# A two-block transformer kernel on one core: part of a depthwise convolution moved from VectorE to ScalarE and GpSimd, with a new order of modulation units and new places of release

## Chip, core and metric

The kernel runs on one core of a Trainium2 chip, as one program. The metric is the device time of one execution in microseconds (us), lower is better. The engines are called PE (TensorE, matrix multiplications), DVE (VectorE), ACT (ScalarE), POOL (GpSimd) and SP (SyncE, which issues nearly all transfers from memory). They run side by side, each working through its own list in order, and meet only at semaphores: an instruction that waits holds up everything behind it on its engine.

## The reference, as far as it matters

The input is 256 tokens of width 1024. A first block runs two layers, each a mixer and then a mixture of 32 experts; a second block of two layers (feed-forward, attention, feed-forward) follows. The change is mostly in the mixer of the first block, which runs twice:

```
mod  = silu(c) @ w_ada[l] + b_ada[l]                # 6 x 1024 modulation numbers
sh1, sc1, g1, sh2, sc2, g2 = split(mod, 6)
h    = rms_norm(x) * (1 + sc1) + sh1
proj = h @ w_in[l]                                  # 1024 -> 3584
a, g, u_pool, gate_a, gate_b = parts of proj        # 512, 512, 512, 1024, 1024 wide
v    = a * sigmoid(g)
v    = depthwise causal convolution of v over 31 tokens, + conv_b
y_a  = silu(layer_norm(v)) @ w_conv_out + b_conv_out
y_b  = (causal window means of u_pool - u_pool) @ pool_w * pool_scale
x    = x + g1 * ((sigmoid(gate_a) * y_a + sigmoid(gate_b) * y_b) @ w_out[l])
```

All of it is float32. The convolution gives each of its 512 channels 31 weights of its own.

## The kernel before

**Layout.** Channels lie on the 128 partitions and tokens along them, so the 512 channels of the convolution are four groups `cv[:, c, :]` of 128 x 256. The input projection is 14 steps `i` on PE (two groups of 128 outputs each, 32 matmul records in the profile); steps 0 to 3 give `a` and its gate, 4 and 5 the pooling input, 6 to 13 the branch gates.

**The ring.** Large weights come through four buffers of 3 MB in SBUF, the ring. Every load is a unit with a number; unit n lies in slot n mod 4. In a mixer the numbers are: 3, 6, 7, 10, 11 for the five loads of `w_in` (`WIN_1`, three steps each, unit 10 for steps 9 to 11), 4, 5, 8, 9, 12 for the loads `u` = 3 to 7 of the modulation weights (`ADA_1`), 14 for the convolution's output and the pooling weights (`BRANCH_1`), 15 and 18 for `w_out` (`OUT_1`), 13, 16 and 17 for modulation weights of the next layer (`AHEAD_1`). SP sends them in a list written out by hand. Before it sends a unit it waits (`acquire`) until the unit that lay in that slot before was released. The list of a mixer runs: units 3, 4, 5, 6, 7, 8, 9, then four small loads of the router's weights, then 10, 11, 14, 12, 15, 13, 16, 18, 17, and then the experts. A compute engine waits for a unit in `wait_landed`; its first two thirds and the last have a semaphore each.

**Modulation units.** `ada_unit` on DVE multiplies a modulation unit with the condition: eight dependent steps of 128 x 768 into one of two `acc` buffers, and then it releases the unit's slot. PE sums `acc` over partitions (`ada_sum`, called by `ada_later`), DVE adds the bias (`mod1`). From its third unit on, `ada_unit` first waits until PE has summed the unit two places earlier, which used the same `acc`: `ada_unit` of `u` = 7 waits for the third `ada_sum`, the one of `u` = 5, which PE runs after projection step 13.

**Convolution.** `conv(c)` on DVE is one multiply and 30 dependent multiply-adds of 128 x 256, each reading the padded input `vpad` shifted by one token. `glu(pair)` makes two groups of that input, from the sigmoid that ACT evicts after steps 1 and 3. DVE's list was: units 3 and 4, `glu(0)`, `conv(0)`, `glu(1)`, `conv(1)`, `mod1` of 3 and 4, `conv(2)`, `conv(3)`; then a wait for the token sums (`S.ln1`), the layer norm's mean, unit 5, a wait for the root (`S.lnd`), the layer norm's scale, unit 6, `yb` (eight instructions), `mod1` of 5 and 6, unit 7, `ya` (eight).

**PE's list.** Steps 0 to 13, with `ada_later(3)` after step 2, `ada_later(4)` after 3, the four sums over `cv` after 11, and those over its squares after 12; then `ada_later(5)`, the pooling product (L1207), `ada_later(6)`, the product y_a (needs two `yb` for its first quarter), `ada_later(7)`, the product with `w_out`. After the last use of a unit PE waits for its own last matmul and then releases the slot. POOL makes the window means between the evictions of steps 4 and 5 and the pooling product.

Of the kernel before, what the change touches and what calls it, by code (L numbers as in the profile page):

```python
# [17 lines left out]
F32 = mybir.dt.float32  # L18
F32R = mybir.dt.float32r
ALU = mybir.AluOpType  # L20
# [117 lines left out]
MIXER = ("vec_t ada_acc ada_sum ada_mod ada_part sq sum std rstd hn h proj ev v conv ln1 lnc lnq ln2 lnd lnz lns "  # L138
# [15 lines left out]
def build(nc, a, out, scratch):  # L154
    with ExitStack() as ctx:
# [15 lines left out]
        act = sb("act", [P, 2, 2, T])  # L171
        bias = sb("bias", [P, NH, T])
# [530 lines left out]
        def _(pe):  # L703
# [433 lines left out]
            for l in range(L):  # L1137
# [13 lines left out]
                for i in range(14):  # L1151
# [28 lines left out]
                    if g == 2 or i == 13:  # L1180
                        pe.wait_ge(S.proj, i + 1)
                        release(pe, unit)
                    if i == 2:
                        ada_later(3, 5, 1)
                    elif i == 3:
                        ada_later(4, 4, 1)
                    elif i == 11:

                        for c in range(KC):
                            pe.wait_ge(S.conv, c + 1)  # L1190
                            last = mm(ps[:, 6, 0:T], ones[:], cv[:, c, :], start=(c == 0), stop=(c == KC - 1))
# [28 lines left out]
                pe.wait_ge(S.ya_t, 4)  # L1220
                release(pe, BRANCH_1)
                ada_later(7, 4, units_in(6))
                pe.wait_ge(S.mix, 4)
                for j in range(4):
# [3 lines left out]
                    for c in range(2):  # L1228
                        last = project(ps[:, j, c * T:(c + 1) * T],
                                       lambda k: w3(unit)[:, j % 3, k, c * P:(c + 1) * P], lambda k: ga[:, k, :])  # L1230
                    last.then_inc(S.o_t, 1)
                    if j >= 2:
                        pe.wait_ge(S.o_t, j + 1)
                        release(pe, unit)
# [74 lines left out]
            for l in range(L):  # L1309
                A = attention[l]  # L1310
                for f in range(2):
# [99 lines left out]
                    pe.wait_ge(A.mm, 1)  # L1411
                    release(pe, M0)
# [118 lines left out]
                    pe.wait_ge(A.wused, PAIR_AT[M1, 1] + 2)  # L1531
                    release(pe, M1)
# [13 lines left out]
                    pe.wait_ge(A.wused, LOCAL_AT)  # L1546
                    release(pe, M2)
# [33 lines left out]
        def _(eng):  # L1581
# [7 lines left out]

            def squares(src, ready=None, first=0):  # L1590

                for k in range(KD):
                    if ready is not None:
                        eng.wait_ge(ready, first + k)
                    square(k, src(k))
# [132 lines left out]
            for l in range(L):  # L1728
# [13 lines left out]
                shift(0, 0, 3)  # L1742
                for pair in range(2):
                    eng.wait_ge(S.proj, 2 + 2 * pair)
                    act_(sg[:, 2 * pair:2 * pair + 2, :], ps[:, 1 + 2 * pair, :].rearrange("p (c t) -> p c t", c=2),
                         ACT.Sigmoid).then_inc(S.ev, 1)
                for pair in range(2):
# [1268 lines left out]
```

## Time and profile before

| What | Value |
|---|---|
| Runs shown | 2015.21, 2016.56, 2021.18 us; median 2016.56 |
| The profiled execution's own time | 2018.86 us, of which the span of its instructions is 2017.0 us |
| PE busy | 1937.6 us (96%) |
| DVE busy | 1289.5 us (64%) |
| ACT busy | 735.5 us (36%) |
| POOL busy | 70.3 us (3%) |
| Granted TensorE clock, mean | 0.976 of 2.4 GHz |
| DMA | 546.99 MB, mean 271 GB/s |

How to read it: a busy share is the time in which an engine had an instruction running, over the whole span, and so an average over stages with different limits. What a wait costs is seen only in its own stage. The profile's times count from the start of the span; the mixer of the first layer lies at 43 to 235 us, that of the second at 496 to 685 us.

### The profile page before, as it was taken

Reading aid. Unit: us, or ns where it says so; the run is one execution under the profiler, and the core shown is the slowest. Engines: PE = TensorE matmul, PEld = TensorE weight load, DVE = VectorE, ACT = ScalarE, POOL = GpSimd, SP = SyncE. Lnnn points to the kernel's source line nnn. Section 1 sums busy time; section 2 is a strip of 40 time slices with the busy share of each in tenths; the row PEclk is TensorE's granted clock in tenths of the full one; section 3 lists DMA queues with packets and bytes.
Section 4 is the critical chain, followed back from the end, with each engine's and each line's share of the span. In section 5 each row is a group of like instructions: output and inputs, shape, how many; then the busy total and the mean of one; then the engine's idle time right before and its main releaser. Section 6 shows DMA issues by size and latency. Waiting matters only on the chain.

```text
span 2017.0 us, 29866 instructions
## 1 busy us (share of the span) xinstructions
PE 1937.6 (96%) x11691; PEld 1547.6 (77%) x11691; DVE 1289.5 (64%) x2018; ACT 735.5 (36%) x1248; POOL 70.3 (3%) x111
## 2 busy tenths in 40 slices
PE   7999899998999899998999999999999999999998
PEld 7888645555888645545999887899989998878887
DVE  5999423435998324335788757666668887575555
ACT  2021222223021222224433556544464436555445
POOL 0101000000201000000000002000000000110000
PEclk6999799999999799999999999999999999999999
DMA  9859899997858799998599842677638996526651
GB/s 352 306 167 326 320 414 406 406 419 272 290 177 314 312 408 402 418 413 300 209 328 349 272 126 84 231 247 254 216 126 292 327 349 158 147 75 205 202 189 40
DMA packets 266958, 546.99 MB, mean 271 GB/s; under 512 B 31042, under 2 KB 187212, under 8 KB 242252
## 3 DMA queue, kind: packets, MB, share of 16 engines
q1 hardware_dynamic: 266828, 545.19, 74.7%
q8 instruction: 89, 1.46, 0.3%
q14 instruction: 41, 0.34, 0.1%
HBM read 544.08 MB, written 4.22 MB: 272 GB/s over the span
## 4 chain that ended last, share of the span: by engine, by line
PE 70%; DVE 18%; issue 4%; ACT 4%; SPq 2%; DMA 1%; POOL 1%; DVEq 0%; ACTq 0%; POOLq 0%
PE ps L859 11%; PE ps L783 10%; PE ps L709 8%; DVE acc L2083 6%; PE ps L960 6%; PE ps L740 4%; PE ps L742 4%; PE ps L741 4%; PE ps L811 3%; PE ps L770 3%; DVE arena L2217 3%; DVE wsp L2138 2%; PE ps L772 2%; PE ps L926 2%; SPq L444 2%
## 5 line engine op out<-in xcount | busy, mean ns | idle before, releaser
L2138 DVE TENSOR_TENSOR wsp<-ring,wsp 128x1024 fp32r<-128x1024 f32 x264 | 321.5, 1223 | 173.6 <-ACT wsp L1625 166.8
L1625 ACT ACTIVATE wsp<-ring 128x1024 fp32r<-128x1024 f32 x264 | 277.9, 1056 | 322.7 <-PE ps L742 196.1
L740 PE MATMUL ps<-hsp,wsp 128*128 128x256 f32 x1120 | 319.6, 285 | 5.0 <-DVE hsp L2613 3.0
L741 PE MATMUL ps<-hsp,wsp 128*128 128x256 f32 x1120 | 316.9, 283 | 0.0
L742 PE MATMUL ps<-hsp,wsp 128*128 128x256 f32 x1120 | 316.8, 283 | 0.0
L709 PE MATMUL ps<-arena,ring 128*128 128x256 f32 x1280 | 283.0, 381 | 4.1 <-PE ps L709 2.7
L709 PEld LDWEIGHTS ps<-arena,ring 128*128 128x128 f32 x1280 | 242.8, 191 | 39.0 <-issue 5.0
L783 PE MATMUL ps<-wsp,asp 128*128 128x512 f32 x1056 | 255.4, 394 | 1.6 <-DVE wsp L2138 0.2
L859 PE MATMUL ps<-ring,hpick 128*64 128x512 f32 x1024 | 230.5, 603 | 8.1 <-issue 8.1
L783 PEld LDWEIGHTS ps<-wsp,asp 128*128 128x128 f32 x1056 | 194.1, 188 | 50.1 <-DVE wsp L2138 9.7
L740 PEld LDWEIGHTS ps<-hsp,wsp 128*128 128x128 f32 x1120 | 214.8, 192 | 7.7 <-DVE wsp L2138 3.6
L741 PEld LDWEIGHTS ps<-hsp,wsp 128*128 128x128 f32 x1120 | 214.9, 192 | 0.3
L742 PEld LDWEIGHTS ps<-hsp,wsp 128*128 128x128 f32 x1120 | 214.9, 192 | 0.0
L2083 DVE SCALAR_TENSOR_TENSOR acc<-ring,cvec,acc 128x768 f32<-128x768 f32 x196 | 199.6, 1018 | 10.2 <-DVE wsp L2138 3.6
L859 PEld LDWEIGHTS ps<-ring,hpick 128*64 128x64 f32 x1024 | 75.0, 140 | 156.1 <-issue 156.1
L2474 DVE TENSOR_REDUCE rt<-ps 64x1 f32<-64x2 f32 x64 | 10.1, 158 | 205.5 <-PE ps L886 204.4
L2217 DVE SCALAR_TENSOR_TENSOR arena<-arena,vec 128x256 f32<-128x256 f32 x240 | 127.3, 530 | 8.6
L2411 DVE SCALAR_TENSOR_TENSOR x<-ps,mod,x 128x256 f32<-128x256 f32 x240 | 100.0, 478 | 49.4 <-PE ps L927 48.0
L960 PE MATMUL ps<-ring,turned_e 128*64 128x512 f32 x512 | 116.9, 598 | 0.5 <-DVE y_low L2466 0.5
L770 PE MATMUL ps<-hsp,wsp 128*128 128x512 f32 x288 | 102.0, 398 | 0.0
L1689 ACT ACTIVATE silu_e<-ps 128x256 f32<-128x256 f32 x32 | 12.3, 383 | 216.3 <-PE ps L859 216.3
L2466 DVE TENSOR_TENSOR y_low<-ps,y_high 128x512 fp32r<-128x512 f32 x60 | 41.5, 692 | 65.2 <-ACT y_high L1682 65.2
(280 smaller groups left out, 2778.3 us busy)
## 6 DMA issues: line engine op xcount, KB each, us to landing
ring<-in_w_expert_gate_dram SPq DMA_DIRECT2D x64, 1024.0 KB, 8.8
ring<-in_w_expert_up_dram SPq DMA_DIRECT2D x64, 1024.0 KB, 11.1
ring<-in_w_expert_down_dram SPq DMA_DIRECT2D x64, 1024.0 KB, 10.3
ring<-in_ada_w_dram SPq DMA_DIRECT2D x48, 1152.0 KB, 9.3
ring<-in_ffn_w_gate_dram SPq DMA_DIRECT2D x44, 1024.0 KB, 11.8
ring<-in_ffn_w_up_dram SPq DMA_DIRECT2D x44, 1024.0 KB, 13.9
ring<-in_ffn_w_down_dram SPq DMA_DIRECT2D x44, 1024.0 KB, 5.2
ring<-in_w_ada_dram SPq DMA_DIRECT2D x32, 1152.0 KB, 12.0
```

The source lines that it names most:

```text
L709: last = mm(dst, wk(k), rhs(k), start=(k == 0), stop=(k == n - 1))
L740: mm(dst, hi, v_hi, start=start, stop=False, skip_group_check=True)
L741: mm(dst, hi, v_lo, start=False, stop=False, skip_group_check=True)
L742: return mm(dst, lo, v_hi, start=False, stop=stop, skip_group_check=True)
L770: mm(ps[:, 2 * g + c, :], hi[:, g, k % 2, cols], hsp[:, :, k, :], start=(k == 0), stop=False)
L783: last = mm(yps(hf, dh), tok, w[:, wide_cols(dh)], start=start, stop=(final and c == 1 and tok is t_lo), skip_group_check=True)
L859: last = mm(ps[halves(t), i % 2, :], hpick[:, m % 2, k, i % 2 * P + CAP * t:i % 2 * P + CAP * (t + 1)], w3(unit)[:, 0:2, k, :], start=(k = ...
L960: last = mm(ps[halves(t), 4 + dh, :], turned_e[:, i % 2, c, halves(t)], wdown(unit)[:, c, wide_cols(dh)], start=(c == 0), stop=(c == 1))
L1625: act_(split_part(at % SPLITS, 0, n), piece(unit, n), ACT.Identity).then_inc(S.whi, 1)
L2083: last = v_.scalar_tensor_tensor(acc[:, slot, :], w[:, k, :], cond[:, k:k + 1], acc[:, slot, :], ALU.mult, ALU.add)
L2138: v_.tensor_tensor(split_part(at % SPLITS, 1, n), piece(unit, n), split_part(at % SPLITS, 0, n, F32), ALU.subtract).then_inc(S.wlo, 1)
L2217: last = v_.scalar_tensor_tensor(cv[:, c, :], vpad[:, c, j:j + T], vB[:, j * KC + c:j * KC + c + 1], cv[:, c, :], ALU.mult, ALU.add)
```

## The change

**Convolution.** `conv(3)` leaves DVE. ACT multiplies the fourth group's input with each of the 31 weights (`weigh_taps`, one activation of 128 x 256 each, in 15 pairs and a single one), two or three pairs after its evictions of steps 4 to 10. POOL adds the pairs up: 15 additions (14 of 128 x 512, one of 128 x 256) and a last one of 128 x 256 into `cv[:, 3, :]`, for which PE now waits with `S.conv_3`. On POOL's list they stand ahead of the window means.

**Modulation units on DVE.** Unit `u` = 4 moves from before `glu(0)` to after `conv(1)`; units 5, 6 and 7 each move forward, 5 to before the wait for `S.ln1`, 6 and the first half of 7 to before the wait for `S.lnd`, the second half of 7 to before `yb`. PE's `ada_later(4)` moves from after step 3 to after step 8. SP's list is not changed.

**Release.** PE no longer waits for its own matmuls to release slots; ACT releases them where it waits for the same results anyway. This is also done for three units of the attention in the second block. PE's wait for all four `mix` additions becomes four waits, spread over the first product.

```diff
@@ block.tensor
                     last.then_inc(S.proj, 1)
-                    if g == 2 or i == 13:
-                        pe.wait_ge(S.proj, i + 1)
-                        release(pe, unit)
                     if i == 2:
                         ada_later(3, 5, 1)
-                    elif i == 3:
+                    elif i == 8:
                         ada_later(4, 4, 1)
                     elif i == 11:
                         for c in range(KC):
-                            pe.wait_ge(S.conv, c + 1)
+                            if c < KC - 1:
+                                pe.wait_ge(S.conv, c + 1)
+                            else:
+                                pe.wait_ge(S.conv_3, 1)
...
-                pe.wait_ge(S.ya_t, 4)
-                release(pe, BRANCH_1)
                 ada_later(7, 4, units_in(6))
-                pe.wait_ge(S.mix, 4)
+                def mixed(k):
+                    if j == 0 and c == 0 and k % 2 == 0:
+                        pe.wait_ge(S.mix, k // 2 + 1)
+                    return ga[:, k, :]
...
-                    if j >= 2:
-                        pe.wait_ge(S.o_t, j + 1)
-                        release(pe, unit)
...
-                    pe.wait_ge(A.mm, 1)
-                    release(pe, M0)
-                    pe.wait_ge(A.wused, PAIR_AT[M1, 1] + 2)
-                    release(pe, M1)
-                    pe.wait_ge(A.wused, LOCAL_AT)
-                    release(pe, M2)
@@ block.scalar
+                def weigh_taps(*pairs):
+                    for m in pairs:
+                        if m == 0:
+                            eng.wait_ge(S.v, 2)
+                        elif m >= 4:
+                            eng.wait_ge(S.tap_add, m - 3)
+                        for n in range(min(2, TAPS - 2 * m)):
+                            j = 2 * m + n
+                            last = act_(tap_pair(m)[:, n, :], vpad[:, KC - 1, j:j + T], ACT.Identity,
+                                        scale=vB[:, j * KC + KC - 1:j * KC + KC],
+                                        bias=row(vA, ROWS_1, "conv_b", KC - 1) if j == 0 else 0.0)
+                        last.then_inc(S.tap, 1)
                 for pair in range(2):
                     eng.wait_ge(S.proj, 5 + pair)
+                    if pair:
+                        release(eng, WIN_1[1])
...
+                    weigh_taps(2 * pair, 2 * pair + 1)
                 for i in range(6, 14):
                     eng.wait_ge(S.proj, i + 1)
+                    if i in (8, 11, 13):
+                        release(eng, WIN_1[(8, 11, 13).index(i) + 2])
...
+                    if i < 9:
+                        weigh_taps(2 * i - 8, 2 * i - 7)
+                    elif i < 11:
+                        weigh_taps(*range(3 * i - 17, 3 * i - 14))
@@ block.vector
                 ada1(3)
-                ada1(4)
                 glu(0)
                 conv(0)
                 glu(1)
                 conv(1)
+                ada1(4)
+                conv(2)
                 mod1(3, 5)
                 mod1(4, 4)
-                conv(2)
-                conv(3)
+                ada1(5)
                 eng.wait_ge(S.ln1, 1)
...
-                ada1(5)
+                ada1(6)
+                ada1(7, 0, 4)
                 eng.wait_ge(S.lnd, 1)
...
-                ada1(6)
+                ada1(7, 4, KD)
...
                 mod1(5, 5)
                 mod1(6, 4)
-                ada1(7)
...
@@ block.gpsimd
+                for m in range(1, TAPS // 2 + 1):
+                    eng.wait_ge(S.tap, m + 1)
+                    if m > 1:
+                        eng.wait_ge(S.tap_add, m - 1)
+                    n = min(2, TAPS - 2 * m)
+                    g_.tensor_tensor(taps[:, 0:n, :], taps[:, 0:n, :], tap_pair(m)[:, 0:n, :], ALU.add
+                                     ).then_inc(S.tap_add, 1)
+                eng.wait_ge(S.tap_add, TAPS // 2)
+                g_.tensor_tensor(cv[:, KC - 1, :], taps[:, 0, :], taps[:, 1, :], ALU.add).then_inc(S.conv_3, 1)
                 eng.wait_ge(S.ev, 4)
```

## Rows read from the trace of the kernel before

**Rows 1.** The page, the chain that ended last, share of the span by engine.

```profile
PE 70%; DVE 18%; issue 4%; ACT 4%; SPq 2%; DMA 1%; POOL 1%; DVEq 0%; ACTq 0%; POOLq 0%
```

**Rows 2.** Waits of PE, 66 to 208 us: total us, times, longest us.

```profile
PE ps L709 <- PE ps L709: 1.4, 3, 0.5
PE ps L726 <- PE ps L709: 1.4, 3, 0.5
PE ps L1191 <- DVE arena L2217: 0.9, 1, 0.9
PE ps L709 <- POOL arena L2943: 0.7, 1, 0.7
```

**Rows 3.** Timeline of PE, first mixer: start, us, ..., [idle before <-releaser].

```profile
113.44 20.96 PE L709 MATMUL ps<-arena,ring 128*128 128x256 f32 x96 [0.45 <-PE ps L709]
...
146.32 7.07 PE L709 MATMUL ps<-arena,ring 128*128 128x256 f32 x32
153.84 1.47 PE L726 MATMUL ps<-ones,acc 128*128 128x1 f32 x12 [0.45 <-PE ps L709]
...
160.21 14.06 PE L709 MATMUL ps<-arena,ring 128*128 128x256 f32 x64
```

**Rows 4.** Timeline of SP, first mixer: start and length of DMA issues.

```profile
73.14 8.38 SPq L444 DMA_DIRECT2D ring<-in_w_ada_dram  x6
...
96.45 20.37 SPq L444 DMA_DIRECT2D ring<-in_w_in_dram  x6
...
147.53 1.71 SPq L444 DMA_DIRECT2D ring<-in_w_ada_dram  x3
```

**Rows 5.** Timeline of ACT, first mixer.

```profile
42.88 3.30 ACT L1613 ACTIVATE arena<-arena,mod 128x256 f32<-128x256 f32 x8 [25.49 <-DVE arena L2132]
60.62 0.60 ACT L1745 ACTIVATE arena<-ps 128x512 f32<-128x512 f32 x1 [14.44 <-PE ps L709]
```

**Rows 6.** Timeline of DVE, first mixer.

```profile
65.13 0.69 DVE L2207 TENSOR_TENSOR arena<-arena,ps 128x512 f32<-128x512 f32 x1 [0.24 <-DVE acc L2083]
...
66.30 15.59 DVE L2217 SCALAR_TENSOR_TENSOR arena<-arena,vec 128x256 f32<-128x256 f32 x30
...
82.97 22.07 DVE L2217 SCALAR_TENSOR_TENSOR arena<-arena,vec 128x256 f32<-128x256 f32 x30
...
147.53 1.75 DVE L2239 RECIPROCAL std<-std 128x256 f32<-128x256 f32 x1 [0.24 <-DVE acc L2083]
...
151.31 7.42 DVE L2083 SCALAR_TENSOR_TENSOR acc<-ring,cvec,acc 128x768 f32<-128x768 f32 x7
158.97 3.23 DVE L2245 SCALAR_TENSOR_TENSOR arena<-ps,vec,arena 128x256 f32<-128x256 f32 x8 [0.24 <-PE ps L1207]
...
175.75 8.30 DVE L2083 SCALAR_TENSOR_TENSOR acc<-ring,cnext,acc 128x768 f32<-128x768 f32 x7
```

**Rows 7.** Timeline of POOL, 105 to 180 us.

```profile
171.52 5.31 POOL L2943 TENSOR_TENSOR arena<-arena 128x512 f32<-128x512 f32 x4 [67.79 <-DVE arena L2254]
```

**Rows 8.** DMA issues at 78.75, 148.87, 96.45, 96.87 us; last: us to landing.

```profile
ring<-in_w_ada_dram SPq DMA_DIRECT2D x1, 768.0 KB, 17.4
ring<-in_w_ada_dram SPq DMA_DIRECT2D x1, 768.0 KB, 9.4
ring<-in_w_in_dram SPq DMA_DIRECT2D x1, 1024.0 KB, 7.4
ring<-in_w_in_dram SPq DMA_DIRECT2D x1, 1024.0 KB, 10.0
```

**Rows 9.** The chain that ended last, in order of time: start, us, what.

```profile
235.20 4.33 issue
239.54 9.36 PE ps L859 x32
252.62 7.02 PE ps L859 x32
...
564.65 20.97 PE ps L709 x96
```

More of the change, by code:

```diff
@@ L136 @@
 SMALL_1, SMALL_2 = 4, 5
-MIXER = ("vec_t ada_acc ada_sum ada_mod ada_part sq sum std rstd hn h proj ev v conv ln1 lnc lnq ln2 lnd lnz lns "
+MIXER = ("vec_t ada_acc ada_sum ada_mod ada_part sq sum std rstd hn h proj ev v conv tap tap_add conv_3 ln1 lnc lnq ln2 lnd lnz lns "
          "upad pooled yb_t yb ya_t ya mix o_t xm").split()
@@ L171, in build, with tap_pair @@
         act = sb("act", [P, 2, 2, T])
+        taps = nc.alloc_sbuf_tensor_at("taps", [P, 8, T], F32, offset=silu_at)
+        def tap_pair(m):
+            at = 2 + (m - 1) % 3 * 2 if m else 0
+            return taps[:, at:at + 2, :]
         bias = sb("bias", [P, NH, T])
@@ L1229, in _ @@
                         last = project(ps[:, j, c * T:(c + 1) * T],
-                                       lambda k: w3(unit)[:, j % 3, k, c * P:(c + 1) * P], lambda k: ga[:, k, :])
+                                       lambda k: w3(unit)[:, j % 3, k, c * P:(c + 1) * P], mixed)
                     last.then_inc(S.o_t, 1)
-                    if j >= 2:
-                        pe.wait_ge(S.o_t, j + 1)
-                        release(pe, unit)
                     if j == 1:
@@ L1588, in square @@
                 act_(tA[:, k, :], src, ACT.Square).then_inc(S.sq, 1)
[L1590 to L1595, printed above, removed]
             def root(n, bank):
@@ L1742, in _, with used @@
                 shift(0, 0, 3)
+                def used(s, count, unit):
+                    eng.wait_ge(s, count)
+                    release(eng, unit)
                 for pair in range(2):
@@ L1746, in _ @@
                          ACT.Sigmoid).then_inc(S.ev, 1)
+                    if pair == 0:
+                        used(S.proj, 3, WIN_1[0])
+                def weigh_taps(*pairs):
[10 more added lines that the diff above has]
+                        last.then_inc(S.tap, 1)
                 for pair in range(2):
                     eng.wait_ge(S.proj, 5 + pair)
+                    if pair:
+                        release(eng, WIN_1[1])
                     eng.wait_ge(S.upad, 1)
@@ L1773, in _ @@
                 table(ACT.Sqrt)
-                squares(xk, S.xm, 1)
+                used(S.ya_t, 4, BRANCH_1)
+                for k in range(KD):
+                    if k == 4:
+                        used(S.o_t, 3, OUT_1[0])
+                    elif k == 6:
+                        used(S.o_t, 4, OUT_1[1])
+                    eng.wait_ge(S.xm, k + 1)
+                    square(k, xk(k))
                 root(1, bank=6)
@@ L1970, in evict @@
                             eng.wait_ge(A.mm, 1)
+                            release(eng, M0)
                         else:
                             eng.wait_ge(A.wused, 4 if n < 2 else 2 * n)
+                        if n == 5:
+                            release(eng, M1)
                         for c in range(1 if name == "k" else 2):
@@ L2040, in _ @@
                     hi_mix(19)
+                    release(eng, M2)
                     softmax(5)
@@ L2187, in _, with ada1 @@
             for l in range(L):
-                def ada1(u):
-                    ada_unit(0, l, ADA_1[u], u - AHEAD, (u - AHEAD) % 2, cvec)
+                def ada1(u, k0=0, k1=KD):
+                    ada_unit(0, l, ADA_1[u], u - AHEAD, (u - AHEAD) % 2, cvec, 0, k0, k1)
                 def mod1(u, bank):
```

## Prediction

> **What bounds the kernel now.** I read the chain of the page first: PE holds 70% of it and DVE 18% [rows 1]. So I went to the mixer, where the change lies, and to PE's waits there. The reader is to see how small they are: from 66 to 208 us PE stops three times 0.5 us before the next product (L709) and three times before a modulation sum (L726), each time for its own last matmul, because it releases a slot; 0.9 us for the last convolution group and 0.7 us for the fourth `mix` addition [rows 2]. That is the whole prize: 4.4 us of a stretch of 142. Then I read the lists of the engines that PE depends on: SP's issues [rows 4], the first evictions [rows 5], DVE's list [rows 6], GpSimd's additions [rows 7], and the time from an issue to its landing [rows 8]. In the mixer DVE works without a pause, and each of its long stretches ends just ahead of PE's need: little on its list can be moved back without PE feeling it.
>
> **The parts, one by one.**
>
> *PE's release waits and the spread wait for `mix`.* Of the six 0.5 us waits, three lie ahead of step 9 and count only if nothing later sets step 9 (below). The one after step 13 goes into the chain below. The two after y_a and after the third `w_out` quarter are gained: 1.0 us. The 0.7 us at `mix` is gained too, since the sum of unit 7 (1.47 us [rows 3]) now runs while the last addition ends. At the convolution 0.9 us are gained in the first mixer and the 0.3 us of step 11's release in both. So I take 2.9 us for the first mixer and 2.0 for the second. The attention's three releases: 0 to 0.5 us each by [rows 2], six in all, 0 to 3; I take 1.0, a third, because no row shows them on the chain. ACT's releases come where it waits for the same matmuls, so no load starts later by them.
>
> *Weighing on ACT.* A 128 x 256 activation took 3.30 / 8 = 0.41 us [rows 5]; four after each of steps 4 to 8 are 1.7 us in a step that takes 20.96 / 3 = 7.0 us of PE [rows 3]. Hidden. The last five (2.1 us) come after step 10, three additions and the last one follow (each 5.31 / 4 = 1.33 us or less [rows 7], 4.7 us in all): `conv_3` is there some 7 us after step 10, and PE needs it after step 11 and three sums. Hidden; without that cover it costs 1 us.
>
> *Additions on GpSimd.* They read SBUF while DVE's multiply-adds read two operands from it. The only rows of such a meeting: seven steps of a unit took 8.30 us beside one 128 x 512 addition against 7.42 without [rows 6, 7], 0.88 us for each addition; and the window means made `conv(1)` 22.07 us instead of 15.59 [rows 6]. So 14 whole and two half additions cost DVE about 13.2 us per mixer, of the 16 us that `conv(3)` gave back.
>
> *Unit 4 behind `conv(1)`: the part that decides.* The unit of `u` = 4 lies in slot 1, and so does unit 9. Before, DVE was done with it 0.24 us ahead of the `glu` at 65.13, at 64.9, and SP passed unit 9 without a wait within its issues from 73.14 on [rows 4, 6]. Now it is released when `conv(1)` and the unit itself are done. ACT ends the first sigmoid at 61.2 [rows 5]; from the start of `glu(0)` to the second step of `conv(1)` DVE took 82.97 - 65.13 = 17.8 us, the 30 steps 15.59, a unit 7.42 and a first step of some 0.65 [rows 6]: 61.3 + 17.8 + 15.6 + 8.1 = 102.8. By then steps 4 to 7 have been evicted (step 9 began at 113.44 and steps are 7.0 us apart, so step 4 ended near 84.5; a sum and a wait less ahead of it, it now ends near 82.5), and seven additions have met DVE: 7 x 0.88 = 6.2, so the release comes at 109.0. Until then SP stands at unit 9, and behind it on its list stand the router's loads and unit 10, the weights of steps 9 to 11. From there the rows give: three issues of a modulation unit take 1.7 us, the last lands 9.4 us after its issue [rows 4, 8], 10.7 after the first. Before, unit 9's last piece landed at 78.75 + 17.4 = 96.2, and the second piece of unit 10, with the router's loads between them, at 96.87 + 10.0 = 106.9 [rows 8], again 10.7 later. So step 9 can start at 109.0 + 21.4 = 130.4. It started at 113.44 [rows 3], when its weights had been there for 6.6 us: 17.0 us lost. Its bounds: with no loss by the additions the release comes at 102.8, and with the router's loads free the two pieces follow the unit 3.0 us apart (0.4 + 10.0 - 7.4 [rows 8]), so 102.8 + 10.7 + 6.0 = 119.5, 6.1 us lost; with whole additions lost (7 x 1.33) 133.5, 20.1 us.
>
> *Restart of PE.* Behind a pause of 4.3 us, 32 matmuls took 9.36 us, the next such 32 took 7.02 [rows 9]: 2.3 us for a restart at a lower clock. I take that after a long pause; bounds 0 and 3.5.
>
> *Unit 7 ahead of the scale of the layer norm.* Its `ada_unit` waits for the third modulation sum, which PE runs only after step 13, and the root, the scale, the second half of unit 7 and `yb` stand behind it on DVE; y_a waits for two `yb`. Let E be step 13's end (146.32 + 7.07 = 153.4). Before, y_a began at 160.21 [rows 3], E + 6.8. Now: sum E + 1.5 (its 0.5 us release wait gone), 0.24 for the semaphore; reciprocal, scale and a first step 151.31 - 147.53 = 3.8, seven steps 7.42, a semaphore 0.24 and two `yb` 0.8 [rows 6]: E + 14.0. 7.1 us lost per mixer, whatever the transfers do, and another restart of 2.3. Ahead of it DVE has unit 6 with the window means now beside it (8.1 + 6.5 us) against some 16 us of steps 12 and 13 and the sums between them on PE: covered by 1 or 2 us.
>
> *A rule against the change.* The row gives 0.88 us for an addition that meets DVE [rows 6, 7]. The Trainium skill, SBUF — State Buffer, section "Who interferes with whom", has a VectorE instruction with two SBUF inputs and a GpSimd instruction that reads SBUF exclude each other, the later one blocked to the end of the earlier. By the row the release is at 109.0; by that rule, every addition lost whole, it would be near 112. The trace agrees that a DVE step waits beside an addition, and shows less than the whole of it lost.
>
> **The sum.** First mixer 17.0 + 2.3 + 7.1 + 2.3 - 2.9 = +25.8. The second runs the same list with step 9 at 564.65 [rows 9] instead of 113.44, everything 451.2 later: 17.0 + 2.3 + 7.1 + 2.3 - 2.0 = +26.7. Second block -1.0. Together +51.5, on the profiled execution's 2018.86: 2070.4. That execution was 2.3 above the median of the runs shown, so the forecast is 2068.
>
> **The rivals.** (a) *The slot wait is shorter*: the additions cost DVE nothing and unit 10 lands close behind unit 9. 6.1 instead of 17.0 per mixer, so 2068 - 21.8 = 2046. For it: half of the additions' time may fall into pauses. Against it: the 22.07 us stretch.
>
> (b) *Every addition blocks DVE whole*: 7 x (1.33 - 0.88) = 3.1 us more per mixer, 2074. This is what the skill's rule would do here. For it: GpSimd's stretches repeat without a pause, so a step in between rarely gets through; against it the one row of 0.88.
>
> (c) *Unit 10 is not late*: if SP reached unit 10 by 89, step 9 would start near 112 as PE asks for it. Then only the chain behind unit 7 is left: three release waits more (-1.5) and no 17.0 + 2.3: 2068 - 2 x 20.8 = 2026. Against it: even alone on DVE, unit 4 ends no sooner than 102.8.
>
> (d) *Faster: PE's own waits were the bound and both of DVE's moves are covered.* It decides if the release comes before 89 and the third sum before `lnd`; then all waits of [rows 2] are won, 2068 - 2 x (20.8 + 9.4) = 2008. Against it: the third sum stands behind step 13 in PE's list, and both waits are in the order of the lists, not in durations.
>
> **How the numbers follow.** Forecast 0.64, (a) 0.14, (b) 0.12, (c) 0.05, (d) 0.04, none of these 0.01. The forecast's own bounds, restarts of 0 to 3.5 us and landings a few us to either side, give 2056 to 2080; reaching to (a) and (b) with their own spread gives 2042 to 2084. A measurement of this kernel tells about 0.3% (6 us) from no change. All but (d) lie beyond it on the slow side, (c) by a little: slower 0.94, same 0.02, faster 0.04.
>
> **What would show it.** In the changed kernel's profile: SP without an issue from about 76 to 109 us and 451 us later; PE idle 15 to 20 us ahead of step 9, ended by the landing of `w_in`; DVE's steps lengthened where GpSimd adds; a DVE pause ahead of unit 7 ended by PE's sum (L726), and PE idle 6 to 8 us ahead of y_a, ended by `yb`; a lower granted clock behind both pauses. The prediction is wrong if unit 9's issue doesn't wait for DVE, if unit 4 on DVE ends before 95 us, or if PE reaches y_a 7 us after step 13 as before.

## The result, and the profile after

The changed kernel took 2061.53 us (median; 2060.32 to 2061.99), the kernel before 2015.88 us beside it: 1.022 of before, 95% interval 1.0201 to 1.0238, so 2.2% slower. The forecast was 2068 us. The profiled execution's span is 2060.1 us, 43.1 more than before.

First the page: in the chain that ended last, the shares by engine. Against [rows 1] DVE has lost two points, and DMA has three where it had one.

```profile
PE 71%; DVE 16%; issue 4%; ACT 4%; DMA 3%; SPq 2%; DVEq 0%; POOL 0%; ACTq 0%
```

Then PE's waits in the first mixer, 60 to 208 us (total, times, longest). The small waits of [rows 2] are all gone, and two large ones stand in their place.

```profile
PE ps L715 <- DMA ring<-in_w_in_dram: 19.5, 1, 19.5
PE ps L715 <- DVE arena L2277: 7.7, 1, 7.7
```

The timeline of PE, beside [rows 3]. Step 9 starts at 130.69 instead of 113.44, and its row, steps 9 to 11, takes 1.6 us longer. Step 13 ends at 163.44 + 7.07 = 170.5; y_a starts 13.7 us later (6.8 before) and takes 2.1 us longer. The last two rows are the sums of the next norm and the first product of the experts.

```profile
130.69 22.56 PE L715 MATMUL ps<-arena,ring 128*128 128x256 f32 x96 [19.48 <-DMA ring<-in_w_in_dram]
...
163.44 7.07 PE L715 MATMUL ps<-arena,ring 128*128 128x256 f32 x32
170.35 1.40 PE L732 MATMUL ps<-ones,acc 128*128 128x1 f32 x12
...
184.20 16.18 PE L715 MATMUL ps<-arena,ring 128*128 128x256 f32 x64 [7.67 <-DVE arena L2277]
...
230.53 3.62 PE L725 MATMUL ps<-arena,ones 128*128 128x256 f32 x16
...
262.57 7.99 PE L865 MATMUL ps<-ring,hpick 128*64 128x512 f32 x26 [4.39 <-issue]
```

Why the weights of step 9 are late: SP's waits between 70 and 150 us show a single one, for DVE, ahead of unit 9.

```profile
SPq L446 <- DVEq L397: 33.7, 1, 33.7
```

In SP's timeline, beside [rows 4], the six issues of units 8 and 9, 8.38 us long before, span 37.52 us for it, and unit 10 (`in_w_in_dram`) is issued from 120.25 instead of 96.45.

```profile
72.74 37.52 SPq L450 DMA_DIRECT2D ring<-in_w_ada_dram  x6
...
120.25 11.93 SPq L450 DMA_DIRECT2D ring<-in_w_in_dram  x6
```

What DVE does in that time, beside [rows 6]: its timeline. It idles 4.27 us ahead of `glu(0)`, where unit 4 stood before. The 30 steps of `conv(1)` take 18.25 us, against 15.59 without company on GpSimd (`conv(0)` in [rows 6]; `conv(1)` itself took 22.07 there, beside the window means), and seven steps of unit 4 take 10.98 instead of 7.42. Unit 4 is done, and slot 1 free, 0.25 us ahead of the row at 108.85. Further down DVE idles 4.16 us for PE's third modulation sum ahead of unit 7, and four of unit 7's steps stand ahead of the scale, four ahead of `yb` (L2277).

```profile
60.96 0.69 DVE L2238 TENSOR_TENSOR arena<-arena,ps 128x512 f32<-128x512 f32 x1 [4.27 <-ACT arena L1741]
...
78.80 18.25 DVE L2248 SCALAR_TENSOR_TENSOR arena<-arena,vec 128x256 f32<-128x256 f32 x30
...
97.61 10.98 DVE L2114 SCALAR_TENSOR_TENSOR acc<-ring,cvec,acc 128x768 f32<-128x768 f32 x7
108.85 0.41 DVE L2244 TENSOR_SCALAR arena<-arena,vec 128x256 f32<-128x256 f32 x1 [0.25 <-DVE acc L2114]
...
171.86 0.62 DVE L2111 TENSOR_SCALAR acc<-ring,cvec 128x768 f32<-128x768 f32 x1 [4.16 <-PE ps L732]
...
178.69 4.25 DVE L2114 SCALAR_TENSOR_TENSOR acc<-ring,cvec,acc 128x768 f32<-128x768 f32 x4
183.18 3.23 DVE L2277 SCALAR_TENSOR_TENSOR arena<-ps,vec,arena 128x256 f32<-128x256 f32 x8 [0.24 <-DVE acc L2114]
```

GpSimd's additions, from its timeline: 1.36 to 2.0 us each, by the means of the rows. Three fall into `conv(1)`, four into unit 4.

```profile
84.75 1.38 POOL L2960 TENSOR_TENSOR taps<-taps 128x512 f32<-128x512 f32 x1 [41.02 <-ACT taps L1754]
90.92 2.72 POOL L2960 TENSOR_TENSOR taps<-taps 128x512 f32<-128x512 f32 x2 [4.78 <-ACT taps L1754]
97.67 4.03 POOL L2960 TENSOR_TENSOR taps<-taps 128x512 f32<-128x512 f32 x2 [4.03 <-ACT taps L1754]
104.58 3.21 POOL L2960 TENSOR_TENSOR taps<-taps 128x512 f32<-128x512 f32 x2 [2.88 <-ACT taps L1754]
```

Last the busy times by stretch (length, then busy time of PE, PEld, DVE, ACT and POOL, the granted clock, DMA share, GB/s). From 113.5 to 133.8, in the pause ahead of step 9 and its first three microseconds, the granted clock is 0.50, so 1.2 GHz, and again from 178.5 to 188.4, around the start of y_a; between the two it is full.

```profile
113.50:133.80 20.30, 3.11 (x7) 2.52 (x8) 19.16 (x34) 0.00 (x0) 0.89 (x1) 0.50 0.88 281
134.00:178.00 44.00, 42.54 (x210) 37.67 (x208) 19.14 (x20) 16.47 (x30) 22.00 (x20) 1.00 0.63 218
178.50:188.40 9.90, 4.20 (x10) 3.38 (x11) 7.62 (x15) 2.86 (x5) 0.00 (x0) 0.50 1.05 388
```

**Where the time went.** For each profile I took the time from the first product of the input projection to the first product of the experts, in both layers (mixer and routing), and the rest of the span. All differences are to the kernel before.

| Kernel | ratio, 95% interval | mixer 1 | mixer 2 | rest of the span |
|---|---|---|---|---|
| before | 1 | 196.0 | 192.9 | 1628.1 |
| after | 1.022 (1.0201 to 1.0238) | 218.6 (+22.6) | 217.9 (+25.0) | 1623.6 |
| e1_unit4_first | 1.0036 (1.0023 to 1.0049) | 198.9 (+2.9) | 197.1 (+4.1) | 1624.6 |
| e2_unit7_late | 1.0122 (1.0101 to 1.0144) | 208.9 (+12.9) | 209.5 (+16.6) | 1627.6 |
| e3_both_back | 0.9933 (0.9917 to 0.995) | 189.4 (-6.6) | 186.8 (-6.1) | 1628.1 |
| e4_sp_order | 1.0075 (1.0058 to 1.0092) | 206.0 (+10.0) | 202.2 (+9.2) | 1625.6 |
| e5_unit4_alone | 1.0199 (1.0178 to 1.022) | 214.9 (+18.9) | 214.0 (+21.1) | 1627.3 |
| e6_conv_alone | 1.0032 (1.0021 to 1.0042) | 199.7 (+3.6) | 195.8 (+2.9) | 1625.2 |
| e7_release_alone | 0.9976 (0.9965 to 0.9987) | 194.8 (-1.2) | 190.7 (-2.2) | 1624.6 |
| e8_narrow_adds | 1.0163 (1.0136 to 1.0191) | 213.5 (+17.5) | 211.2 (+18.3) | 1623.5 |
| e9_unit5_split | 0.9934 (0.992 to 0.9947) | 188.7 (-7.4) | 187.2 (-5.8) | 1628.0 |
| e10_third_acc | 1.0205 (1.0183 to 1.0228) | 215.4 (+19.4) | 215.1 (+22.2) | 1623.9 |
| e11_conv_early | 0.9987 (0.9977 to 0.9997) | 196.5 (+0.5) | 192.5 (-0.4) | 1627.4 |
| e12_router_first | 1.0207 (1.0192 to 1.0223) | 214.2 (+18.2) | 213.9 (+21.0) | 1627.0 |

The rest of the span lies between 1623.5 and 1628.1 us without a clear order: kernels with the edit in the attention stand at both ends (e8 and e3), those without it between 1625.2 and 1628.1. So differences of some 4 us between two profiles there say nothing about an edit; the mixers' columns do. The column of mixer 1 has a scatter of its own: its first 16 matmuls, behind a pause of 1.7 us, took 5.0 us (e7, e10) to 6.5 us (before) until the next row began, in mixer 2 4.5 to 5.2 us. So in mixer 1 less than some 1.5 us says nothing either.

### The profile page after: what moved, and what is told of

It is laid out like the page before. It is cut to its first block, busy times and chain, and to the rows that moved or that the text cites. A ratio compares the mean times of both kernels' runs of the same rounds, so it can differ in the third digit from the quotient of the medians.

```text
span 2060.1 us, 29924 instructions
## 1 busy us (share of the span) xinstructions
PE 1936.3 (94%) x11691; PEld 1550.5 (75%) x11691; DVE 1269.7 (62%) x1956; ACT 760.7 (37%) x1310; POOL 119.6 (6%) x143
## 3 DMA queue, kind: packets, MB, share of 16 engines
HBM read 544.08 MB, written 4.22 MB: 266 GB/s over the span
## 4 chain that ended last, share of the span: by engine, by line
PE 71%; DVE 16%; issue 4%; ACT 4%; DMA 3%; SPq 2%; DVEq 0%; POOL 0%; ACTq 0%
PE ps L865 11%; PE ps L715 9%; PE ps L789 9%; PE ps L966 6%; DVE acc L2114 5%; PE ps L746 4%; PE ps L748 4%; PE ps L747 4%; PE ps L817 3%; PE ps L776 3%; DVE arena L2248 3%; DVE wsp L2169 2%; PE ps L778 2%; DMA ring<-in_ffn_w_up_dram 2%; PE ps L932 2%
## 5 line engine op out<-in xcount | busy, mean ns | idle before, releaser
L715 PE MATMUL ps<-arena,ring 128*128 128x256 f32 x1280 | 287.3, 386 | 54.6 <-DMA ring<-in_w_in_dram 39.3
L715 PEld LDWEIGHTS ps<-arena,ring 128*128 128x128 f32 x1280 | 247.4, 194 | 89.4 <-DMA ring<-in_w_in_dram 39.5
L2114 DVE SCALAR_TENSOR_TENSOR acc<-ring,cvec,acc 128x768 f32<-128x768 f32 x196 | 212.5, 1084 | 10.1 <-DVE wsp L2169 3.6
L747 PEld LDWEIGHTS ps<-hsp,wsp 128*128 128x128 f32 x1120 | 214.9, 192 | 0.3
L748 PEld LDWEIGHTS ps<-hsp,wsp 128*128 128x128 f32 x1120 | 214.9, 192 | 0.0
L2248 DVE SCALAR_TENSOR_TENSOR arena<-arena,vec 128x256 f32<-128x256 f32 x180 | 96.2, 534 | 6.4
L3011 POOL TENSOR_TENSOR arena<-arena,stat 128x512 f32<-128x512 f32 (+1 forms) x32 | 34.0, 1083 | 1125.6 <-DVE stat L2834 1125.6
```

The source lines that it names most:

```text
L715: last = mm(dst, wk(k), rhs(k), start=(k == 0), stop=(k == n - 1))
L747: mm(dst, hi, v_lo, start=False, stop=False, skip_group_check=True)
L748: return mm(dst, lo, v_hi, start=False, stop=stop, skip_group_check=True)
L2114: last = v_.scalar_tensor_tensor(acc[:, slot, :], w[:, k, :], cond[:, k:k + 1], acc[:, slot, :], ALU.mult, ALU.add)
L2248: last = v_.scalar_tensor_tensor(cv[:, c, :], vpad[:, c, j:j + T], vB[:, j * KC + c:j * KC + c + 1], cv[:, c, :], ALU.mult, ALU.add)
```

## The experiments

**Unit 4 back, unit 7 back, both back.** Each undoes one of the two moves on DVE in the changed kernel.

e1:

```diff
                 ada1(3)
+                ada1(4)
                 glu(0)
...
                 conv(1)
-                ada1(4)
                 conv(2)
```

e2:

```diff
-                ada1(7, 0, 4)
                 eng.wait_ge(S.lnd, 1)
...
-                ada1(7, 4, KD)
...
                 mod1(6, 4)
+                ada1(7)
```

e3 has both.

> The changed kernel (2061.5 us) with unit 4 of the modulation back ahead of the first glu on DVE; all else of the change stays. Theory (slot 1 held by unit 4 keeps SP from sending unit 9 and, behind it, unit 10): SP passes unit 9 in the seventies, the 19.5 us pause of PE ahead of step 9 and its 1.6 us restart are gone in both mixers, the pause of 7.7 us ahead of y_a stays; 2061.5 - 2 x 21.1 = 2019, 2016 to 2026. Rival 1 (DVE's list is the bound, its order doesn't matter): what step 9 wins is lost again at step 11 or at the layer norm, 2045 to 2062. Rival 2 (the additions on GpSimd delay DVE and so unit 10): at most 2 x 6 us less, 2050 or more.

> The changed kernel with unit 7 of the modulation whole again and behind the last mod1 (after yb), as before the change; all else stays. Theory (unit 7 waits for the third modulation sum and holds up the layer norm's scale and yb): y_a starts some 7 us after step 13 instead of 13.7, the pause of 7.7 us and the 2.1 us restart behind it are gone in both mixers, the pause ahead of step 9 stays; 2061.5 - 2 x 9.8 = 2042, 2040 to 2048. Rival (yb is late for the root of the layer norm or for unit 6 beside the window means, not for unit 7): the pause shrinks by less than 3 us, 2055 or more.

> The changed kernel with unit 4 back ahead of the first glu and unit 7 back behind yb; the convolution on ScalarE and GpSimd, the releases on ScalarE and the earlier units 5 and 6 stay. Theory (the two moves are the whole loss, and the rest of the change gains PE's release waits): 2061.5 - 2 x (21.1 + 9.8) = 2000, 1999 to 2010, so faster than before (2016) by 6 to 16. Rival (the additions cost DVE or PE as much as they free): 2014 or more.

Measured: e1 2025.44 us (1.0036), e2 2044.80 (1.0122), e3 2005.90 (0.9933). Against 1.022 that is 1.84, 0.98 and 2.87 points, some 37, 20 and 58 us: the two moves add up (1.84 + 0.98 = 2.82), and without them the rest of the change is 0.67% faster than before. In PE's timeline of e1 step 9 waits for nothing, and y_a is as late as in the changed kernel.

```profile
111.47 20.97 PE L715 MATMUL ps<-arena,ring 128*128 128x256 f32 x96
...
163.63 16.66 PE L715 MATMUL ps<-arena,ring 128*128 128x256 f32 x64 [7.89 <-DVE arena L2277]
```

PE's timeline of e2 shows the reverse.

```profile
129.67 22.76 PE L715 MATMUL ps<-arena,ring 128*128 128x256 f32 x96 [19.12 <-DMA ring<-in_w_in_dram]
...
175.58 14.06 PE L715 MATMUL ps<-arena,ring 128*128 128x256 f32 x64
```

All three theories hold, and all four rivals fall by the times. e1 and e2 name the causes; above all, DVE's list is not the bound whatever its order, as rival 1 of e1 had it.

**Is it SP's queue? Unit 10 ahead of unit 9.** Unit 4 stays late; only SP's list is changed.

```diff
                 ada_unit(0, l, a.w_ada, 5)
-                ada_unit(0, l, a.w_ada, 6)
...
-                for u in (3, 4):
-                    group_unit(0, l, WIN_1[u], a.w_in, WIN_GROUPS[u])
+                group_unit(0, l, WIN_1[3], a.w_in, WIN_GROUPS[3])
+                ada_unit(0, l, a.w_ada, 6)
+                group_unit(0, l, WIN_1[4], a.w_in, WIN_GROUPS[4])
```

> The changed kernel with one step of SP's list changed: unit 10 (the weights of steps 9 to 11) is sent ahead of unit 9 and behind the router's loads; unit 4 stays behind the second convolution group on DVE. Theory (unit 10 is late only because it stands behind unit 9 in SP's list): SP waits for slot 2 after step 5 (some 92 us) and unit 10 is there before step 9, near 112 us; the pause ahead of step 9 is gone though slot 1 is released as late as now (109 us); 2061.5 - 2 x 21.1 = 2019, 2016 to 2028. Rival (the late release itself is what counts, by the transfers that bunch up behind it: unit 11 or 14 becomes late in its place): the pause moves to step 12 or to the pooling product, 2035 to 2062.

Measured: 2034.50 us (1.0075). PE's timeline:

```profile
111.00 20.97 PE L715 MATMUL ps<-arena,ring 128*128 128x256 f32 x96
...
145.47 3.78 PE L1203 MATMUL ps<-arena,ones 128*128 128x256 f32 x8 [3.98 <-ACT arena L1781]
```

Slot 1 is released as late as in the changed kernel (the first row of `conv(2)` starts at 108.78 on DVE), and yet step 9 waits for nothing. So it is the place behind unit 9 in SP's list that made unit 10 late; that part of the theory is shown. The time is above its range, though, and just short of the rival's; what the rival asks for, weights that are late elsewhere, isn't seen: PE waits for no transfer in either mixer. DVE's list is now 5 to 8 us behind that of e1: the norm's mean starts at 144.54 instead of 139.10, and PE waits 4.0 us for its squares and restarts at the lower clock. The place ahead of `glu(0)` was free for unit 4 (4.27 us of idle time in the changed kernel), and the place behind `conv(1)` isn't.

**The router's loads between the two units.** The same list, with unit 9 behind the router's loads, directly ahead of unit 10.

```diff
                 ada_unit(0, l, a.w_ada, 5)
-                ada_unit(0, l, a.w_ada, 6)
                 sp.dma_start(wr[:, :, 0:GRP], a.w_router_group[lc].rearrange("a (k p) n -> p (a k) n", p=P)
...
+                ada_unit(0, l, a.w_ada, 6)
                 for u in (3, 4):
                     group_unit(0, l, WIN_1[u], a.w_in, WIN_GROUPS[u])
```

> The changed kernel with the four loads of the router's weights ahead of unit 9 in SP's list, so that unit 10 is sent right behind unit 9 when slot 1 comes free at some 109 us. Theory (of the 21.7 us from the release to step 9, about 5 are the router's issues between the two units): step 9 starts some 5 us sooner in both mixers, 2061.5 - 10 = 2051, 2048 to 2056. Rival (the two units' 6 MB set the landing, the router's loads only fill the gap): 2059 or more.

Measured: 2058.40 us (1.0207, an interval that overlaps the one of the changed kernel); the mixers are 4.4 and 4.0 us shorter. SP's timeline:

```profile
107.63 1.44 SPq L450 DMA_DIRECT2D ring<-in_w_ada_dram  x3
109.17 16.72 SPq L450 DMA_DIRECT2D ring<-in_w_in_dram  x6
```

PE's timeline:

```profile
124.64 22.97 PE L715 MATMUL ps<-arena,ring 128*128 128x256 f32 x96 [14.77 <-DMA ring<-in_w_in_dram]
```

From the release (the next row of DVE starts at 107.65) to step 9 it is 17.0 us instead of 21.8. So about 5 us of that stretch were the router's loads, as the theory says, and 17.0 is close to the 16.7 that the prediction had as the bound for this case. The time, though, is above the theory's range (2048 to 2056) and 0.6 us short of the rival's 2059: of the 8.4 us that the two mixers win, the rest of the span loses 3.4 (1627.0 against 1623.6 in the table), which is within its scatter. So the row shows the theory's term, and the time alone decides nothing.

**Unit 4 alone, in the kernel before.**

```diff
                 ada1(3)
-                ada1(4)
                 glu(0)
...
                 conv(1)
+                ada1(4)
+                conv(2)
                 mod1(3, 5)
                 mod1(4, 4)
-                conv(2)
                 conv(3)
...
-                    elif i == 3:
+                    elif i == 8:
                         ada_later(4, 4, 1)
```

> The kernel before with one thing of the change: unit 4 on VectorE behind conv(1) instead of ahead of glu(0), with its sum on PE behind step 8 instead of step 3; conv(3) stays on VectorE, nothing is added on GpSimd, PE still releases. Theory (the place of unit 4 alone costs the pause ahead of step 9): with the window means beside conv(1) as before, slot 1 is released at some 105 us instead of 64.9, unit 10 lands 21 us later, step 9 starts at 125 to 127 instead of 113.4, with a restart of 1.6 us behind it, in both mixers: before + 2 x 14 = + 28, + 22 to + 34. Rival (the pause needs the additions on GpSimd): + 0 to + 8.

Measured: 2059.48 us (1.0199), 40 us more than before. DVE's timeline:

```profile
78.70 20.05 DVE L2217 SCALAR_TENSOR_TENSOR arena<-arena,vec 128x256 f32<-128x256 f32 x30
...
99.31 9.38 DVE L2083 SCALAR_TENSOR_TENSOR acc<-ring,cvec,acc 128x768 f32<-128x768 f32 x7
108.95 0.41 DVE L2213 TENSOR_SCALAR arena<-arena,vec 128x256 f32<-128x256 f32 x1 [0.25 <-DVE acc L2083]
```

PE's timeline:

```profile
130.23 22.74 PE L709 MATMUL ps<-arena,ring 128*128 128x256 f32 x96 [17.05 <-DMA ring<-in_w_in_dram]
```

The rival (the pause needs the additions) falls: the release comes at the same 108.7. Here it is the window means that lengthen `conv(1)` and unit 4, by 4.46 + 1.96 = 6.4 us, as much as the additions do in the changed kernel, where the window means come later. The time is 6 us above the range: I had let the convolution begin a whole unit sooner, but `glu(0)` then waits 4.22 us for ACT's sigmoid (it starts at 60.85), and so step 9 comes at 130.2 instead of 125 to 127.

**The additions narrowed.** GpSimd adds the first 8 tokens only.

```diff
-                    g_.tensor_tensor(taps[:, 0:n, :], taps[:, 0:n, :], tap_pair(m)[:, 0:n, :], ALU.add
+                    g_.tensor_tensor(taps[:, 0:n, 0:8], taps[:, 0:n, 0:8], tap_pair(m)[:, 0:n, 0:8], ALU.add
```

> The changed kernel with GpSimd's 15 pair additions narrowed to the first 8 of 256 tokens, so the sum of the fourth channel group is left out for the others; order, waits and ScalarE's work stay. Theory (each whole addition ahead of the release costs VectorE 0.88 us): slot 1 is released some 6 us sooner (103 instead of 109), and step 9 starts 6 us sooner in both mixers; 2061.5 - 12 = 2049, 2045 to 2055. Rival (additions block VectorE whole): 9 us per mixer, 2043 or less. Rival (they cost VectorE nothing): 2058 or more.

Measured: 2051.95 us (1.0163). DVE's timeline:

```profile
77.36 15.59 DVE L2248 SCALAR_TENSOR_TENSOR arena<-arena,vec 128x256 f32<-128x256 f32 x30
...
93.52 7.42 DVE L2114 SCALAR_TENSOR_TENSOR acc<-ring,cvec,acc 128x768 f32<-128x768 f32 x7
101.19 0.41 DVE L2244 TENSOR_SCALAR arena<-arena,vec 128x256 f32<-128x256 f32 x1 [0.25 <-DVE acc L2114]
```

PE's timeline:

```profile
122.36 24.00 PE L715 MATMUL ps<-arena,ring 128*128 128x256 f32 x96 [12.59 <-DMA ring<-in_w_in_dram]
```

Both stretches are back at their lengths without company, 15.59 and 7.42 us. So seven additions cost 2.66 + 3.56 = 6.2 us, 0.89 each. (Slot 1 comes free 7.7 us sooner; the other 1.4 us is that this profile's mixer runs that much earlier from `glu(0)` on.) The theory holds; the rival of whole additions lost falls, and so does the one that they cost nothing.

**The convolution alone, and with units 5 and 6 earlier.** Both are the kernel before with `conv(3)` moved to ACT and GpSimd; in the second, unit 5 also stands ahead of the wait for `S.ln1` and unit 6 ahead of the one for `S.lnd`. e6 (with `weigh_taps` on ACT and the additions on GpSimd as in the change):

```diff
                 conv(2)
-                conv(3)
                 eng.wait_ge(S.ln1, 1)
```

e11 has this and

```diff
                 conv(2)
+                ada1(5)
                 eng.wait_ge(S.ln1, 1)
...
-                ada1(5)
+                ada1(6)
                 eng.wait_ge(S.lnd, 1)
...
-                ada1(6)
```

> The kernel before with one thing of the change: the fourth channel group of the convolution weighed on ScalarE and added up on GpSimd; the order of the units on VectorE and the releases on PE stay. Theory (0.88 us of VectorE lost for each addition, 13 of the 16 us that conv(3) took, and PE waits only 0.9 us for the convolution): before - 2, - 6 to + 2. Rival (VectorE's 16 us come back to PE whole): - 10 or less. Rival (the additions block VectorE whole and the window means, now later on GpSimd, hold up the layer norm): + 4 or more.

> The kernel before with the fourth channel group on ScalarE and GpSimd (alone 1.0032 of before), and units 5 and 6 each one place earlier on VectorE as in the change (5 ahead of the token sums, 6 ahead of the layer norm's scale); units 4 and 7 and PE's releases as before the change. Theory (alone, the move lost because unit 6 came 2.9 us late for its sum and PE restarted at the lower clock, 6 us per mixer): before - 6, - 3 to - 9, 0.997 of before. Rival (the additions cost VectorE as much wherever the units stand): 1.000 or more.

Measured: e6 2025.75 us (1.0032), e11 2015.16 (0.9987). PE's timeline of e6:

```profile
158.88 2.65 PE L732 MATMUL ps<-ones,acc 128*128 128x1 f32 x12 [2.90 <-DVE acc L2110]
161.40 16.21 PE L715 MATMUL ps<-arena,ring 128*128 128x256 f32 x64
```

DVE's timeline of e6:

```profile
136.98 10.31 DVE L2110 SCALAR_TENSOR_TENSOR acc<-ring,cvec,acc 128x768 f32<-128x768 f32 x7
```

The theory of e6 missed by some 8 us. The time is that of its last rival, and so is half of the cause: not the additions, but the window means, which GpSimd now makes later. The 16 us that DVE wins lie ahead of the token sums, where it then idles 9.7 us; behind them unit 5 runs beside the window means (10.31 instead of 7.42 us), and unit 6 comes 2.9 us late for its sum. PE restarts at 1.2 GHz (granted clock 0.50 from 158.9 to 163.5). e11 fills the idle time with unit 5, and this wait goes, as expected, but the time is only at the edge of the range (2.6 us less than before by the ratio, 3.1 by the medians) and the mixers end where they ended before (+0.5 and -0.4): the 0.9 us at the convolution was all that PE had to win there, and in the first mixer a restart takes 1.7 us (last section).

**The releases alone.** The kernel before with ACT's releases in place of PE's (mixer and attention) and the spread wait for `mix`; nothing of the convolution or the units. On PE, for one:

```diff
-                    if g == 2 or i == 13:
-                        pe.wait_ge(S.proj, i + 1)
-                        release(pe, unit)
```

> The kernel before with one thing of the change: the slots of the mixer and of the attention are released by ScalarE instead of PE, and PE's wait for the four mix additions is spread; the convolution and all units stay where they were. Theory (PE gains its 0.5 us waits where nothing later takes them back; ahead of step 11 the convolution on VectorE, with its 0.9 us wait, takes them back): 2 to 4 us in each mixer and 1 to 4 in the attention; before - 7, - 4 to - 11. Rival (the waits only overlap others): 0 to - 2.

Measured: 2013.81 us (0.9976, by which it is 4.9 us less). PE's waits, the first mixer above, the second below:

```profile
PE ps L1194 <- DVE arena L2227: 5.1, 1, 5.1
...
PE ps L1194 <- DVE arena L2227: 2.2, 1, 2.2
```

The time lies in the theory's range, and its mechanism is seen: what PE gains ahead of step 11 it gives back at the convolution, 5.1 us in the first mixer and 2.2 in the second. Only -1.2 and -2.2 us are left in the mixers, less than the theory's 2 to 4, and 1.6 us of the first mixer lie in its first 16 matmuls, which the edit doesn't touch. Nothing of the attention's part shows: from the first product of the second block to the end it is 1064.1 us here and 1063.4 before. The other 3.5 us between the two profiles lie in the rest of the span, within its scatter; that the time falls into the theory's range is in part luck.

**A third accumulator for unit 7**, in the changed kernel, so that unit 7 needs no third sum.

```diff
+        third = taps[:, 5:8, :].rearrange("p a t -> p (a t)")
...
+        def acc_of(slot):
+            return third if slot == 2 else acc[:, slot, :]
...
-                    if isinstance(n, int) and n >= 2:
+                    if isinstance(n, int) and n >= 2 and not (isinstance(slot, int) and slot == 2):
...
-                    ada_sum(u - AHEAD, (u - AHEAD) % 2, bank)
+                    ada_sum(u - AHEAD, 2 if u == 7 else (u - AHEAD) % 2, bank)
```

> The changed kernel (2061.5 us) with a third accumulator, for unit 7 alone, laid over the convolution's used-up products: unit 7 no longer waits for the third modulation sum; all orders stay. Theory (VectorE's 4.2 us pause ahead of unit 7 is passed on whole to y_a): unit 7 starts when unit 6 ends, y_a starts 4.2 us sooner, the 7.7 us pause of PE shrinks to some 3.5 in both mixers, 2061.5 - 8 = 2053, 2050 to 2056. Rival (only the eight steps of unit 7 ahead of yb count, the wait is covered): the pause stays at 7.7 us, 2059 or more.

Measured: 2056.27 us (1.0205), 0.3 us above the theory's range; the mixers are 3.2 and 2.8 us shorter. DVE's timeline:

```profile
170.18 0.62 DVE L2115 TENSOR_SCALAR taps<-ring,cvec 128x768 f32<-128x768 f32 x1 [2.55 <-DMA ring<-in_w_ada_dram]
```

PE's timeline:

```profile
182.52 16.00 PE L719 MATMUL ps<-arena,ring 128*128 128x256 f32 x64 [6.06 <-DVE arena L2281]
```

The sum's wait is gone, and y_a comes sooner by what unit 7 does (its pause is 6.1 and 4.6 us instead of 7.7). But unit 7 then waits 2.55 us for its own weights, which SP sends behind the late units: the second wait stood right behind the first. So the wait for the sum is passed on to y_a, but not whole, as the theory had it: PE's pause shrinks by 1.6 and 3.1 us and not by 4.2. The rival, a pause that stays, falls.

**Unit 5 cut in two**, in e3, four steps ahead of the token sums and four behind the mean.

```diff
-                ada1(5)
+                ada1(5, 0, 4)
                 eng.wait_ge(S.ln1, 1)
...
+                ada1(5, 4, KD)
                 ada1(6)
```

> The version with units 4 and 7 back (0.9933 of before), and unit 5 on VectorE cut in two: four steps ahead of the wait for the convolution's token sums, four behind the layer norm's mean. Theory (the 1.6 us that PE waits there behind step 12 in the first mixer come from unit 5, which holds the mean up beside the last additions): that wait goes, 1 to 3 us less, 0.992 of before. Rival (unit 6 then ends too late for its sum ahead of y_a): a new wait of 2 us or more there, 0.994 or more.

Measured: 2003.59 us (0.9934), the same as e3. The 1.6 us wait ahead of the squares' sums is gone, and one of 1.6 us stands ahead of y_a, for ACT's activation of the norm. Neither theory had that. e3 and e9 are the fastest versions, 0.7% below the kernel before.

## Why the prediction was right

**Unit 4 behind conv(1).** Forecast: release at 109.0, step 9 at 130.4. Measured 108.6 and 130.69, and the pieces of the sum came as forecast: the addition's price, the router's loads between the two units, and a queue that stands. e1 takes it out and wins 37 us (forecast 2 x 19.3 = 38.6), e5 puts it alone into the kernel before and loses 40, e4 shows that the queue carries it, and e12 and e8 each shorten one term of it by about its forecast size (4.8 and 6.2 us).

**Unit 7 ahead of the scale.** Forecast: y_a 14.0 us behind step 13; measured 13.7. e2 wins 20 us (forecast 2 x 9.4 = 18.8). e10 adds that the wait for the sum had a landing close behind it.

**Additions on GpSimd.** 0.88 us each by one row, 0.89 by e8. The Trainium skill, SBUF — State Buffer, section "Who interferes with whom", lets the later of two such instructions wait to the end of the earlier. The trace agrees, and single steps of the changed kernel (DVE's timeline from 85.01 to 86.42) show why the cost is still less than a whole addition:

```profile
85.04 1.37 DVE L2248 SCALAR_TENSOR_TENSOR arena<-arena,vec 128x256 f32<-128x256 f32 x1
```

The addition runs from 84.75 to 84.75 + 1.38 = 86.13. The step that was running when it began, from 84.52, took its usual 0.48 us; the next one, begun 0.29 us behind the addition's start, took 1.37 and ended 0.28 us behind the addition's end. So DVE loses 1.37 - 0.48 = 0.89 us, two thirds of the addition. The prediction read the rule as every addition lost whole; that price, rival (b), falls, and the rule stands.

**Restarts.** 2.3 us forecast, 1.6 behind the pause ahead of step 9 and 2.1 behind the one ahead of y_a; in the experiments up to 3.0 (e8's steps 9 to 11 took 24.00 us instead of 20.97).

**What was off.** The forecast was 6.5 us too long, by the profiles 51.5 against 43.1. The step that was mis-sized is *PE's release waits*, put at 2.9 and 2.0 us. In the first mixer y_a came 24.0 us later (184.20 - 160.21 [rows 3]), with its restart of 2.1 us 26.1; the first product of the experts came 23.0 us later (262.57 - 239.54 [rows 9]). So 3.1 us are won behind y_a, where I had 1.7. Of these, 2.7 lie between y_a and the sums of the next norm: before, PE's timeline has them at

```profile
207.12 3.69 PE L719 MATMUL ps<-arena,ones 128*128 128x256 f32 x16 [0.31 <-PE ps L709]
```

so 207.12 - 160.21 = 46.9 us behind the start of y_a, after at 230.53 - 184.20 = 46.3, or 44.2 without the restart. The waits that went show 1.9 us of idle time in the profile before: 0.45 twice for the releases and 0.69 for `mix`, which the forecast had, and 0.31 for the release after the fourth `w_out` quarter, which it had left out. The other 0.8 us come on top of the idle time: a wait that went gave back more than the profile shows for it. (In the second mixer 4.1 us are won there: before, 1.5 us of restart stood behind the wait for `mix`, see the last section.) Without the two moves the waits and the convolution are worth 6.6 and 6.1 us (e3), where the forecast's terms, with the three waits ahead of step 9 and the one after step 13, come to 4.9 and 4.0; 1.1 of the 6.6 us lie in the scatter of the first 16 matmuls. The rest is smaller: 0.9 and 1.1 us in the two mixers for the restarts, and 4.5 us outside the mixers, where the forecast had 1.0 for the attention. e7 has the attention's releases and shows no gain from them, and by the table 4.5 us lie within the scatter of the profiles.

**The rivals.** (a) falls by e8 and e12: release and router's loads cost what they were put at. (c) and (d) fall because SP does stand at unit 9; the kernels that they describe are e1 (2025.44 us, 2026 forecast) and e3 (2005.90, 2008 forecast).

## What to carry to other kernels

Moving a consumer back in one engine's list also moves back the release of its buffer; follow the queue that waits for this release to the next unit behind it that another engine needs, here some 19 us in each mixer for a unit whose own data nobody missed. A list full of work still has free places (ahead of the first sigmoid) and dear ones, and they are read from the idle time in front of each row. Two edits can be worth more together: releases alone won 3.4 us in both mixers (1.6 of them scatter), the convolution with units 5 and 6 earlier none, and both 12.7. The releases alone ran into the wait for the convolution (5.1 and 2.2 us in e7), which the other edit removes.

## What the runs showed of the hardware

A short wait of PE may or may not be followed by a lower granted clock. Ahead of the product with `w_out` PE waits 0.69 us, behind the sum of unit 7. The three microseconds behind this wait, in the first mixer of the kernel before and of e11 (length, busy times of PE, PEld, DVE, ACT and POOL, granted clock, DMA share, GB/s):

```profile
176.90:179.90 3.00, 3.00 (x14) 2.66 (x15) 2.90 (x4) 0.00 (x0) 0.00 (x0) 1.00 1.03 399
175.60:178.60 3.00, 3.00 (x8) 2.37 (x9) 2.90 (x4) 0.00 (x0) 0.00 (x0) 0.53 1.02 399
```

The product took 14.08 us at full clock in the first, 15.77 in e11, and 15.53 in the second mixer of the kernel before (0.51 in its first 3.0 us). So one kernel shows both outcomes behind the same wait. Likewise, the 1.6 us wait of e3 was followed by a step of 7.07 us at full clock, that of e9 by 15.77 us for y_a, at 0.53 in the first 3.0 us. What tells the two outcomes apart these runs don't show. So a fraction of a microsecond that is won can be followed by some 1.5 to 1.7 us that are lost, and short waits are best compared over a whole mixer and over both layers.
